# The low halves of the feed-forward loop: from GpSimd to VectorE in a hybrid encoder layer

**Profile.** How to read it: one execution, slowest core, us unless ns; L and a number is a source line. 1 busy time by engine, 2 the same in 40 slices (tenths; PEclk the granted TensorE clock), 3 DMA queues, 4 the chain that set the end, 5 groups by cost and what they waited for, 6 DMA issues and landing times. The chain is left out here.

```text
span 1809.6 us, 27060 instructions
## 1 busy us (share of the span) xinstructions
PE 1705.2 (94%) x9642; PEld 1578.0 (87%) x9642; DVE 1195.6 (66%) x1473; ACT 608.2 (34%) x1549; POOL 421.5 (23%) x253
## 2 busy tenths in 40 slices
PE   7899899789889999999999999999999999999998
PEld 6888788678778999989989898988989889898987
DVE  5478888768898425345458765767667676666767
ACT  6335445335444324411134221312213131221314
POOL 3210111010111112333323231413314143131410
PEclk9999999989999999999999999999999999999999
DMA  6320230320231522442222110111101011110202
GB/s 187 90 58 1 73 87 7 99 56 1 83 85 49 171 99 72 182 148 88 87 72 71 47 47 24 58 35 46 46 23 58 23 58 36 33 58 12 69 1 101
DMA packets 145884, 119.47 MB, mean 66 GB/s; under 512 B 6763, under 2 KB 130127, under 8 KB 145800
## 3 DMA queue, kind: packets, MB, share of 16 engines
q1 hardware_dynamic: 145800, 118.35, 21.4%
HBM read 95.83 MB, written 22.50 MB: 65 GB/s over the span
## 5 line engine op out<-in xcount | busy, mean ns | idle before, releaser
L1519 PE MATMUL bank<-h2hi,whi 128*128 128x364 f32 (+1 forms) x1056 | 347.7, 329 | 2.1 <-PEq L1525 2.1
L1519 PE MATMUL bank<-h2hi,wlo 128*128 128x364 f32 (+1 forms) x1056 | 347.7, 329 | 0.0
L1519 PE MATMUL bank<-h2lo,whi 128*128 128x364 f32 (+1 forms) x1056 | 347.6, 329 | 0.0
L1050 POOL TENSOR_TENSOR wlo<-wraw,whi 128x1024 fp32r<-128x1024 f32 x77 | 199.1, 2590 | 623.2 <-ACT whi L1046 622.3
L1304 DVE TENSOR_TENSOR x<-bank,x 128x512 f32<-128x512 f32 x270 | 182.5, 689 | 135.2 <-PE bank L1294 130.8
L1519 PEld LDWEIGHTS bank<-h2hi,whi 128*128 128x128 f32 x1056 | 199.1, 189 | 2.7 <-issue 2.3
L1519 PEld LDWEIGHTS bank<-h2lo,whi 128*128 128x128 f32 x1056 | 199.0, 188 | 0.4
L1519 PEld LDWEIGHTS bank<-h2hi,wlo 128*128 128x128 f32 x1056 | 199.0, 188 | 0.0
L164 POOL TENSOR_TENSOR wlo<-wraw,whi 128x1024 fp32r<-128x1024 f32 x30 | 79.9, 2665 | 493.2 <-ACT whi L174 493.2
L742 DVE SCALAR_TENSOR_TENSOR c_sb<-u,dww,c_sb 128x1118 f32<-128x1118 f32 x120 | 178.2, 1485 | 2.4 <-DVE c_sb L742 1.3
L1294 PE MATMUL bank<-whi,mhi 128*128 128x512 f32 x342 | 136.3, 398 | 33.8 <-DVE x L1304 32.6
(11 more groups left out here) (191 smaller groups left out, 3770.1 us busy)
## 6 DMA issues: line engine op xcount, KB each, us to landing
wraw<-in_w_up SPq DMA_DIRECT2D x88, 256.0 KB, 3.2
wraw<-in_w_in SPq DMA_DIRECT2D x30, 512.0 KB, 5.3
wraw<-in_w_down SPq DMA_DIRECT2D x44, 256.0 KB, 2.7
scr_gate<-gst SPq DMA_DIRECT2D x11, 544.0 KB, 4.2
gch<-scr_gate SPq DMA_DIRECT2D x16, 364.0 KB, 3.9
xt<-in_x_prompt SPq DMA_DIRECT2D x8, 512.0 KB, 5.3
kpast<-in_cache_sb_k SPq DMA_DIRECT2D x16, 256.0 KB, 6.7
vpast<-in_cache_sb_v SPq DMA_DIRECT2D x16, 256.0 KB, 4.8
```

Of the source, the lines that this page charges most:

```text
L1050: pool.tensor_tensor(dst, wraw[:, parity, :], hi.bitcast(F32), ALU.subtract).then_inc(sems[2], 1)
L1519: mm = pe.matmul(bank[(3 * tau + c) % 4][:, 0:c1_ - c0], w[:, ws], x[:, k, c0:c1_], start=(k == 0 and n == 0), stop=(k == KT - 1 and n == 2))
```

**Timings so far.**

| what | value |
|---|---|
| median of 3 runs | 1813.63 us |
| span of the profiled execution | 1809.6 us |
| TensorE busy | 1705.2 us, 94% of the span |
| VectorE busy | 1195.6 us, 66% |
| ScalarE busy | 608.2 us, 34% |
| GpSimd busy | 421.5 us, 23% |
| mean granted TensorE clock | 0.983 of full speed |

**Reference program.**

```
def causal_dwconv(x, buf, w, b):          # per channel, over the last W frames
    ...
    return y + b, xp[:, -(width - 1):]

up, new_ffn = causal_dwconv(rmsnorm(x, norm2_g) @ w_up, ffn_buf, ffn_dw_w, ffn_dw_b)
gate, val = jnp.split(up, 2, axis=-1)
x = x + (jax.nn.silu(gate) * val) @ w_down
```

**Modification.** The subtractions in VectorE's list.

GpSimd's part of the feed-forward loop is taken out (it keeps one memset), and the same subtractions are put in VectorE's list. `g_lo` of a chunk follows the `conv` of the next step. A weight's low half follows the steps named in `LO_AT`, behind the `product` where there is one. In the last window the last `g_lo` stands behind the last `product`, ahead of the adds. Semaphores, ScalarE's, SyncE's and TensorE's lists stay as they are.

```diff
-        def make_lo(pool, sems, n, parity, dst, hi):
-            pool.wait_ge(sems[1], n + 1)
-            pool.tensor_tensor(dst, wraw[:, parity, :], hi.bitcast(F32), ALU.subtract).then_inc(sems[2], 1)
+        def make_lo(eng, sems, n, parity, dst, hi):
+            eng.wait_ge(sems[1], n + 1)
+            eng.tensor_tensor(dst, wraw[:, parity, :], hi.bitcast(F32), ALU.subtract).then_inc(sems[2], 1)
...
-                    def g_lo(i, j, c):
-                        pool.wait_ge(g_hi_done, 6 * i + 3 * j + c + 1)
-                        for x0, x1_, sh in pieces(c):
-                            n0 = sh - NCH[c][0]
-                            ins = pool.tensor_tensor(glo[:, j, x0:x1_], cvv[:, (3 * j + c) % 2, x0 + n0:x1_ + n0],
-                                                     ghi[:, j, x0:x1_].bitcast(F32), ALU.subtract)
-                        ins.then_inc(g_lo_done, 1)
-
-                    def window(i, slots):
...
-                        prep(0)
-                        prep(1)
-                        g_lo(i, 0, 0)
-                        prep(2)
-                        g_lo(i, 0, 1)
-                        g_lo(i, 0, 2)
-                        prep(3)
-                        prep(4)
-                        for c in range(3):
-                            g_lo(i, 1, c)
-                        prep(5)
...
+                    def g_lo(i, j, c):
+                        dve.wait_ge(g_hi_done, 6 * i + 3 * j + c + 1)
+                        for x0, x1_, sh in pieces(c):
+                            n0 = sh - NCH[c][0]
+                            ins = dve.tensor_tensor(glo[:, j, x0:x1_], cvv[:, (3 * j + c) % 2, x0 + n0:x1_ + n0],
+                                                    ghi[:, j, x0:x1_].bitcast(F32), ALU.subtract)
+                        ins.then_inc(g_lo_done, 1)
+
+                    LO_AT = {(1, 1): 0, (1, 2): 1, (2, 0): 2, (2, 1): 3, (3, 1): 4, (0, 1): 5}
+
+                    def weight_lo(i, k, s):
+                        w_hi, w_lo = w_of[s]
+                        make_lo(dve, raw5, 6 * i + k, k % 2, w_lo, w_hi)
+
-                    def window(i, last=False):
+                    def window(i, slots, last=False):
                         before = (i, 0, 2)
                         for step in steps(i, last):
                             if before[1] % 2 == 0:
                                 silu(before[0], before[1] // 2, before[2])
                             conv(*step)
+                            if before[1] % 2:
+                                g_lo(before[0], before[1] // 2, before[2])
                             if step[1] % 2:
                                 product(step[0], step[1] // 2, step[2])
+                            k = LO_AT.get(step[1:], 9)
+                            if k < len(slots):
+                                weight_lo(i, k, slots[k])
                             before = step
+                        if last:
+                            g_lo(before[0], before[1] // 2, before[2])
```

More of the change, by code:

```diff
@@ L1709, in _ @@
                     pool.memset(up[:, :, 0:2], 0.0).then_inc(up_init, 1)
-                    def g_lo(i, j, c):
-                        pool.wait_ge(g_hi_done, 6 * i + 3 * j + c + 1)
-                        for x0, x1_, sh in pieces(c):
-                            n0 = sh - NCH[c][0]
-                            ins = pool.tensor_tensor(glo[:, j, x0:x1_], cvv[:, (3 * j + c) % 2, x0 + n0:x1_ + n0],
-                                                     ghi[:, j, x0:x1_].bitcast(F32), ALU.subtract)
-                        ins.then_inc(g_lo_done, 1)
-                    def window(i, slots):
[L1720 to L1723, removed]
-                        prep(0)
-                        prep(1)
-                        g_lo(i, 0, 0)
-                        prep(2)
-                        g_lo(i, 0, 1)
-                        g_lo(i, 0, 2)
-                        prep(3)
-                        prep(4)
-                        for c in range(3):
-                            g_lo(i, 1, c)
-                        prep(5)
-                    with pool.Fori(0, NF - 1) as i:
-                        window(i, PREP5)
-                    window(NF - 1, LAST5)
                 @block.scalar
@@ L1901, in _ @@
                         conv(0, 0, c)
-                    window(0)
+                    window(0, PREP5)
                     for d in range(18):
@@ L1905, in _ @@
                     with dve.Fori(1, NF - 1) as i:
-                        window(i)
+                        window(i, PREP5)
                         for d in range(18):
                             down_add(dve, d, i, dn_ready, dn_ev)
-                    window(NF - 1, True)
+                    window(NF - 1, LAST5, True)
                     dve.wait_ge(cv_done, 12 * NF)
```

**Predicted.** TensorE's feed-forward waits for VectorE's late first adds were taken as the bound; 1809.6 - 31.1 (stall) - 5 x 1.58 (clock) + 0.9 (tail) = 1771.5 us, plus 4.0 around the span: 1775.5 us, range 1771 to 1792 us.

**Effect.** Run time went down by 2.6%.

The changed kernel takes 1770.33 us in the median of four runs (1768.17 to 1771.73), against 1813.73 us for the kernel before (1811.97 to 1814.46): ratio 0.9744, 95% interval 0.9718 to 0.9771. The profiled execution has a span of 1768.9 us.

What follows compares the result with a forecast made beforehand.

Steps and rivals of the forecast that it cites:

- The bound and the cause: Feed-forward loop: TensorE waits 31.1 us for late first adds, since GpSimd's work holds VectorE 6.5 us behind the matmuls.
- Cost on VectorE: A weight's low half of 1024 columns takes 1.21 us on VectorE, from the slope between 364 and 728 columns.
- The 12.1 us of holds: Time per window that GpSimd's work adds to eighteen VectorE instructions, removed by the change; the new work adds 10.6 us.
- The walk through the window: Steps of one loop window keep the matmuls' pace; the first add ends 2.4 us before TensorE needs it.
- Clock: Behind every second loop stall TensorE's clock drops, costing 1.58 us five times; without the stalls this loss goes.
- rival (a): Loop stalls go but the clock still falls five times: 1783.4 us, chance 0.07.
- Tail: Last window: the last activation low half delays the adds by 0 to 1.75 us, taken as 0.9 us.
- the sum: Whole kernel: 1809.6 - 31.1 - 5 x 1.58 + 0.9 = 1771.5 us span, plus 4.0 us: 1775.5 us.
- the terms for stall and clock: In the loop, the savings entered: 31.1 us of TensorE's idle time and 5 x 1.58 us of lower clock.
- The prediction's windows of 72.8 us: Expected length of each loop window after the change, with the clock at 1.00 throughout.
- the 4.0 us "around the span": Whole kernel: the median of the runs lies 4.0 us above the profiled span, added to get the forecast time.

Runs made afterwards that it cites:

- Weights alone: From the changed kernel, the activations' low halves put back on GpSimd, the weights' low halves left on VectorE: 1768.98 us, ratio 0.9745 to the kernel before.
- activations alone: From the changed kernel, the weights' low halves put back on GpSimd, the activations' left on VectorE: 1821.57 us, ratio 1.0032 to the kernel before.
- GpSimd as a writer: From the kernel before, GpSimd makes each loop weight's low half by one 8-column subtraction and eight memsets of zero: 1768.09 us, ratio 0.9736.
- a late add without GpSimd: From the changed kernel, each window's last weight low half done five times on VectorE, behind the last convolution and ahead of the adds: 1829.13 us.

**Why the prediction was right, and where it was not.**

- **The bound and the cause: right.** TensorE stood for a late first add, the lag came from GpSimd's weight subtractions, and without them it goes. The weights alone remove it, the activations alone don't, GpSimd as a writer removes it too, and a late add without GpSimd brings it back.
- **Cost on VectorE: right.** This row of the changed kernel answers to the earlier trace rows:

```profile
L1050 DVE TENSOR_TENSOR wlo<-wraw,whi 128x1024 fp32r<-128x1024 f32 x51 | 62.1, 1218 | 0.0
```

  1.218 us against 1.21 from the slope. The Trainium skill's ratio for a two-operand add (GPSIMD Engine Reference, 3.1) gave 1.32, an estimate: the ratio of the mean rows is 2.59 / 1.218 = 2.13, not 1.96. The 12.1 us of holds were a little short, as the first instruction of a convolution was held too (0.85 us at 1242.03, below), and VectorE's busy time fell by 3.7 us a window, not by 1.5.
- **The walk through the window: right.** First add done 51.3 us after the first up job (1243.84 - 1192.58); the walk had 51.1. ScalarE waited 2.89 and 2.78 us for the raw weights; "some 3 us" was said, and that it costs nothing is shown.
- **Clock: right, against rival (a).** The nine windows from the second on are at 1.00. The lower clock is left in one place, at 971 us behind the 2.1 us wait, where the kernel before has it too. No run shows it in the loop without an idle stretch of TensorE beside it.
- **Tail:** 0.9 us taken; from the start of the last matmul to the end it is 8.66 us (1768.86 - 1760.20) against 7.57 before (1809.64 - 1802.07), 1.1 us.
- **The step that failed is the sum**, in two of its figures, both to the same side. First, the stall was entered as 31.1 us, the idle time that the view of waits shows. Its cost is the difference of the windows: 75.97 - 72.42 = 3.55 us where the row says 3.21, so 0.34 us more in this window. From the up job behind the 2.1 us wait to the last matmul it is 1802.07 - 969.47 = 832.60 us before and 1760.20 - 969.75 = 790.45 after, 42.15 us less; the terms for stall and clock were 39.0. The prediction's windows of 72.8 us had the same fault. Two rows of the kernel before, beside the earlier trace rows, show where the rest is:

```profile
1187.03 0.39 PE L1294 MATMUL bank<-whi,mhi 128*128 128x512 f32 x1
...
1254.69 0.39 PE L1294 MATMUL bank<-w5hi,mhi 128*128 128x512 f32 x1
```

  The row's idle time starts at the end of a matmul of 0.39 us (1256.50), but in a running sequence the next would have started 0.226 us after the last did (eight steps from 1254.69 to 1256.50), so 0.16 us earlier. And the first twelve matmuls after a restart take 2.90 us (1184.13 to 1187.03) where twelve running ones take 2.72: 0.18 us more. Together 3.21 + 0.16 + 0.18 = 3.55. The rows before the change held this already: twelve up jobs of 3.99 us and 108 matmuls of 0.226 us make a window of some 72.3 us, an estimate from them. No rival was built on it. And the range began at 1771 us, though its own terms, 0.9 us of tail and 1.7 us of spread, lead only to 1775.5 - 0.9 - 1.7 = 1772.9 us; no row gives the other 1.9, and even so it did not reach down far enough.
- Second, the 4.0 us "around the span" were not around it. In each of the runs with a span listed the device time is 1.8 us over its own span. By that the profiled execution before took some 1811.4 us, 2.2 us under the median from which the 4.0 was taken. The clock is the likely reason, though none is on record for those runs: later runs of the same kernel go from 1809.19 us at a mean clock of 0.984 to 1822.24 us at 0.974. The change takes this loss from the longer executions too.
- **The account:** 1775.5 - 2.2 (around the span) - 3.15 (stall) + 0.2 (tail) + 0.3 (the up job behind the 2.1 us wait came that much later in the profiled execution) - 0.3 (profiled to median) = 1770.35 us, against 1770.33.

**What to carry to other kernels.**

A GpSimd instruction that reads SBUF is not free help beside a busy VectorE: count what it does to the rows of VectorE's instructions, and compare that with doing the work on VectorE in a wait that is there anyway. Price a stall by the difference of two periods, one with and one without it, or of the period and its matmuls at their running pace, and not by the idle time in the row. Take what lies around the span from the same execution's own time, never from the median of others.

**What the runs showed that was not expected.**

- The same stall can have the lower clock beside it every second time or every time, and for longer: the kernel before, run again beside the experiments, took from 1809.19 to 1822.61 us with mean clocks from 0.984 down to 0.974. The two levels in the loop are 1.2 and 2.4 GHz, and the engine had idled about 2 to 4 us when the clock fell or just before. The 2.1 us wait ahead of an up job has a fall behind it in the changed kernel's profile and none in that of "Weights alone", which from the first up job to the last matmul takes 801.8 us against 803.4. Without the ten stalls the changed kernel's nine runs lie within 1768.04 and 1771.73 us. What decides how often the clock falls was not tried.
- VectorE's `TENSOR_SCALAR`, which reads one tile and two columns of parameters, is held up too. In the kernel before, GpSimd's subtraction for an activation chunk runs from 1241.71 to 1242.68, and beside it this row has 0.85 us in place of 0.47:

```profile
1242.03 0.85 DVE L1856 TENSOR_SCALAR cvv<-up,ffw,prm 128x364 f32<-128x364 f32 x1 [0.94 <-ACT up L1753]
```

  So counting VectorE's two-operand instructions alone is not enough. The holds of this kind that "Weights alone" leaves cost no time there.
- 3.3 us more work a window on VectorE, with the weights' holds left in place, didn't lengthen the stall (3.13 us). The lag is not the sum of holds and work; which hold sets it wasn't separated.
